# Two sublayer ends rebuilt inside PSUM, the modulation split in three, and the last projection turned to rows

## The edit

- **Out and mlp_out.** The eight products stay in the eight banks. Only the first is copied (`first`). DVE scales each in its bank, and PE adds x to the bank with a matmul by the identity (`add_x`). `h_hi`, `h_lo` and the squares are read from the banks; ACT copies x back to SBUF later, among the tiles that follow. POOL adds six squares of eight, and PE takes the last one itself (`last_squares`).
- **The mlp norm.** It is not applied to `ff` any more. Its effect on the eps of the next norm is put into a matrix `floor`, whose sum is added to the squares. The squares of x for it are made during the mlp tiles.
- **Next tile ahead.** The two halves of the second tile behind each norm are rounded and split before the norm's root, and the first tile's products are issued chunk by chunk as `h_lo` comes (`product3_part`). The tiles mlp_in and qk use two banks in turn.
- **Modulation.** The `w_ada` pieces are spread over 76 tiles: three in four of the mlp_in tiles, then all but four of the next 44, up to the last pool_in tile. Two of the six vectors are summed at the end of mlp_out, the others in the attention. `acc` isn't cleared; the first piece overwrites.
- **V by rows.** In the v tiles g is the stationary operand, and 512 columns of the tile move: 12 matmuls a tile for 24. The result lies by tokens. x is transposed and g2 spread over rows during the v tiles, and the last norm is a sum along the row (ACT's accumulator). There is one more load (`final`, 512 KB).

The diff, cut to its core:

```diff
+ADA_AFTER = [n for n in range(32) if n % 4 != 3] + [n for n in range(32, 76) if not 36 <= n < 40]
...
+        def product3_part(out, j, c, h_rest):
+            if c % (DC // 2) == 0:
+                nc.tensor.wait_ge(*rest_at(j, c // (DC // 2)))
+            nc.tensor.wait_ge(h_rest, c + 1)
+            step = add_parts(out, tile_parts(j, c), h_parts(c), c == 0, c == DC - 1)
+            if c % (DC // 2) == DC // 2 - 1:
                 step.then_inc(tile_used, 1)
...
+        def last_squares(bank, added, squared, last, first=True):
+            nc.tensor.wait_ge(sumsq_added, added)
+            mm(banks[bank][:, 0:T], ones, sumsq[:, :], start=first, stop=False)
+            nc.tensor.wait_ge(*squared)
+            mm(banks[bank][:, 0:T], ones, last, start=False, stop=True).then_inc(norm_summed, 1)
+
+        def add_x(c, ready):
+            nc.tensor.wait_ge(*ready)
+            mm(banks[c][:, 0:T], ident, xT[:, c, :], start=False, stop=True, skip_group_check=True).then_inc(res_added, 1)
+
+        nc.tensor.wait_ge(out_copied, 1)
+        last_squares(0, DC - 2, (out_squared, DC), square[:, RING - 1, :])
+
...
+        lag = 3
+        nc.tensor.wait_ge(norm_root, 2)
+        mm(banks[0][:, 0:T], ident, xT[:, 0, :], start=True, stop=False)
+        nc.tensor.wait_ge(res_scaled, 1)
+        mm(banks[0][:, 0:T], ident, first[:, :], start=False, stop=True).then_inc(res_added, 1)
+        for c in range(1, DC + lag):
+            if c < DC:
+                add_x(c, (res_scaled, c + 1))
+            if c == lag:
+                nc.tensor.wait_ge(x_copied, 1)
+            if c >= lag:
+                product3_part(banks[0][:, 0:T], base, c - lag, mlp_h_rest)
+        for n in range(1, FF // P):
+            if n == 1:
+                nc.tensor.wait_ge(x_copied, 2)
+            else:
+                nc.tensor.wait_ge(relu_ready, n - 1)
+            product3(banks[n % 2][:, 0:T], base + n, h_parts)
         base = STREAM["mlp_out"]
-        nc.tensor.wait_ge(ff_rest, FF // P)
-        nc.tensor.wait_ge(norm_root, 2)
+        nc.tensor.wait_ge(x_copied, DC)
         for i in range(DC):
-            if i >= 2:
-                nc.tensor.wait_ge(out_copied, DC + i - 1)
+            if i < 2:
+                nc.tensor.wait_ge(relu_ready, FF // P - 1 + i)
             for k in range(RING):
-                product3(banks[4 + i % 2][:, 0:T], base + i * RING + k, lambda c: (ff_hi[:, k * DC + c, :], ff_lo[:, k * DC + c, :]),
+                if i == 0:
+                    nc.tensor.wait_ge(ff_rest, (k + 1) * DC)
+                if 4 * i + k == 6:
+                    nc.tensor.wait_ge(out_copied, 2)
+                    nc.tensor.wait_ge(sumsq_ready, 2)
+                    mm(banks[0][:, 0:T], ones, scratch2[:, 0, :], start=True, stop=True).then_inc(norm_summed, 1)
+                product3(banks[i][:, 0:T], base + i * RING + k, lambda c: (ff_hi[:, k * DC + c, :], ff_lo[:, k * DC + c, :]),
                          first=k == 0, last=k == RING - 1)
...
+        def mod_sums(bank, at, n):
+            for k in range(DC):
+                m = n * DC + k
+                step = mm(banks[bank][:, at + k:at + k + 1], acc[:, chunk(m)], ones[:, 0:1], start=True, stop=True)
+            step.then_inc(mod_summed, 1)
+
+        nc.tensor.wait_ge(floor_ready, 1)
+        mm(banks[0][:, 0:T], ones, floor[:, :], start=True, stop=False)
+        last_squares(0, 2 * (DC - 2), (out_squared, 2 * DC), square[:, RING - 1, :], first=False)
         nc.tensor.wait_ge(norm_root, 3)
-        norm_sum(5)
-        nc.tensor.wait_ge(ada_added, 2 * DC * RING)
-        for n in range(N_MOD * DC):
-            step = mm(banks[6][:, n:n + 1], acc[:, chunk(n)], ones[:, 0:1], start=True, stop=True)
-        step.then_inc(mod_summed, 1)
-        nc.tensor.wait_ge(out_squared, 2 * DC)
+        nc.tensor.wait_ge(ada_added, DC * RING)
+        mod_sums(0, T, 1)
+        for c in range(1, DC):
+            add_x(c, (res_scaled, DC + c + 1))
+            if c == RING + 1:
+                nc.tensor.wait_ge(mod_ready, 1)
+            if c > RING:
+                nc.tensor.wait_ge(x_squared2, DC + c)
+                mm(banks[0][:, 0:T], ones, relu[:, c - 1 - RING, :], start=c == RING + 1, stop=False)
+        last_squares(0, 2 * (DC - 2) + RING - 1, (x_squared2, 2 * DC), relu[:, RING - 1, :], first=False)
+        mod_sums(1, T, 0)
...
+            product3_part(banks[0][:, 0:T], base, c, att_h_rest)
+        for n in range(1, DC):
+            if n == 1:
+                nc.tensor.wait_ge(x_copied, DC + 1)
+            else:
+                nc.tensor.wait_ge(qk_copied, n - 1)
+            product3(banks[n % 2][:, 0:T], base + n, h_parts)
...
+        nc.tensor.wait_ge(ada_added, 2 * DC * RING)
+        nc.tensor.wait_ge(att_biased, 6)
+        mod_sums(2, 0, 2)
+        mod_sums(2, DC, 3)
         nc.tensor.wait_ge(probs_copied, 4)
         attend(1)
         nc.tensor.wait_ge(att_divided, 2)
-        nc.tensor.wait_ge(att_biased, 6)
-        transpose_probs(0, (2, 3))
+        transpose_probs(0, (3, 4))
+        mod_sums(5, 0, 4)
+        mod_sums(5, DC, 5)
         nc.tensor.wait_ge(probs_copied, 6)
         attend(0)
...
+        def turn_rows(t, n):
+            for k in range(4):
+                step = nc.tensor.transpose(banks[2 * t + n][:, chunk(k)], xT[:, 4 * n + k, chunk(t)], ident)
+            step.then_inc(rows_turned, 1)
+
+        def spread_gain(n):
+            nc.tensor.wait_ge(mod_ready, 5)
+            nc.tensor.wait_ge(rows_copied, n + 1)
+            for k in range(4):
+                step = mm(banks[n][:, chunk(k)], ones, diagonals[:, 4 * n + k, :], start=True, stop=True)
+            step.then_inc(rows_turned, 1)
...
-            for part in range(2):
-                nc.tensor.wait_ge(*rest_at(j, part))
-                for c in range(part * DC // 2, (part + 1) * DC // 2):
-                    step = add_parts(banks[4 + c // 2][:, (c % 2) * T:(c % 2 + 1) * T], tile_parts(j, c),
-                                     (g_hi[:, n % 2, :], g_lo[:, n % 2, :]), n == 0 and c % 2 == 0,
-                                     n == NKEYS - 1 and c % 2 == 1, skip=True)
-                step.then_inc(tile_used, 1)
-        nc.tensor.wait_ge(u_gelu, NKEYS)
-        for c in range(DC):
-            nc.tensor.wait_ge(final_squared, c + 1)
-            mm(banks[0][:, 0:T], ones, acts[:, 2 * DC + c % RING, :], start=c == 0, stop=c == DC - 1).then_inc(final_used, 1)
+            if n == NKEYS - 1:
+                nc.tensor.wait_ge(*rest_at(j, 1))
+                order = [(t, part) for t in range(TT) for part in range(2)]
+            else:
+                order = [(t, part) for part in range(2) for t in range(TT)]
+            for t, part in order:
+                if t == 0:
+                    nc.tensor.wait_ge(*rest_at(j, part))
+                step = add_parts(banks[4 + 2 * t + part][:, :], (g_hi[:, n % 2, chunk(t)], g_lo[:, n % 2, chunk(t)]),
+                                 (w_hi[:, j % 2, half(part)], w_lo[:, j % 2, half(part)]), n == 0, n == NKEYS - 1)
+                if part == 1 if n == NKEYS - 1 else t == 1:
+                    step.then_inc(tile_used, 1)
+            if 8 <= n < 12:
+                turn_rows((n - 8) // 2, n % 2)
+            if 16 <= n < 18:
+                spread_gain(n - 16)
 
...
+            if n == DC - 1:
+                round_half(base + DC + 1, 0)
+            square_out(n, used_at(base + n), 0)
+            if n == 0:
+                nc.scalar.copy(first[:, :], banks[0][:, 0:T]).then_inc(out_copied, 1)
+        round_half(base + DC + 1, 1)
...
+        def scale_y(c, name):
+            y = banks[c][:, 0:T] if c else first[:, :]
+            stt(y, y, col(name, c), rstd[:, :], ALU.mult, ALU.mult).then_inc(res_scaled, 1)
...
+            if n == 12:
+                for c in range(DC):
+                    step = ts(diagonals[:, c, :], ident, modulation(5, c), None, ALU.mult)
+                step.then_inc(mod_ready, 1)
```

More of the change, by code:

```diff
@@ L126, in build @@
     xT = sb("xT", [DC, T])
+    with ExitStack() as last:
+        x_rows = sb("x_rows", [TT, D], last)
+        gain_row, final_row = sb("gain_row", [D], last), sb("final_row", [D], last)
     h_hi, h_lo = sb("h_hi", [DC, T], dt=F32R), sb("h_lo", [DC, T], dt=F32R)
@@ L171, in build @@
         acc = sb("acc", [N_MOD * D], two)
-        sc = sb("silu_c", [DC], two)
-        relu = sb("relu", [RING, T], two)
-        rstd_sq = sb("rstd_sq", [T], two)
     with ExitStack() as three:
@@ L836, in scalar_program @@
         act(cv[:, 12:20, :], cv[:, 12:20, :], ACT.Silu).then_inc(qk_silu, 1)
+        act(sc[:, :], col("c", 0, DC), ACT.Silu).then_inc(silu_ready, 1)
         round_tile(base + 2)
@@ L896, in scalar_program, with square_out @@
             nc.scalar.copy(h_hi[:, 2 * b:2 * b + 2, :], mixT[:, 2 * b:2 * b + 2, :]).then_inc(out_h_rounded, 1)
+        def square_out(n, used, before):
+            nc.scalar.wait_ge(tile_used, used)
+            if n >= RING:
```

(42 more changed lines are left out.)

350 lines of the change are left out of this document (188 added, 162 removed).

## The computation

```
mix = concat(y_m, y_h) @ w_out                      # 8 weight tiles "out"
x   = x + rms_norm(mix, norm_mix_post)
hm  = rms_norm(x, norm_mlp_pre)
ff  = square(relu(hm @ w_mlp_in)) @ w_mlp_out       # 32 tiles "mlp_in", 32 "mlp_out"
x   = x + rms_norm(ff, norm_mlp_post)
mod = silu(c) @ w_ada + b_ada                       # 6 vectors of 1024: sh1 sc1 g1 sh2 sc2 g2
h   = rmsnorm(x, norm1_g) * (1 + sc1) + sh1
q, k, v, u = split(h @ w_in)                        # 8 tiles "qk", 4 "pool_in", 4 "value2"
x   = x + g1 * (concat(attention(q, k, v), pool(u)) @ w_out)      # 8 tiles "out2"
h2  = rmsnorm(x, norm2_g) * (1 + sc2) + sh2
q   = h2 @ w_q                                      # 16 tiles "peer_q"
x   = x + g2 * sum over 16384 experts of gate * gelu(u_e . h2) * v_e  # 128 u tiles, 128 v tiles
out = rmsnorm(x, final_g)
```

## The kernel as it stood

| | us |
|---|---|
| median of 3 runs (1525.64 to 1531.46) | 1529.61 |
| the profiled execution | 1529.28 |
| its span, first to last instruction | 1528.0 |

### Profiler output for the unedited kernel

How to read it: one execution, slowest core, us unless ns; L and a number is a source line. 1 busy time by engine, 2 the same in 40 slices (tenths; PEclk the granted TensorE clock), 3 DMA queues, 4 the chain that set the end, 5 groups by cost and what they waited for, 6 DMA issues and landing times.

```text
span 1528.0 us, 26868 instructions
## 1 busy us (share of the span) xinstructions
PE 1406.2 (92%) x10540; PEld 1321.6 (86%) x10540; DVE 1044.0 (68%) x1998; ACT 830.1 (54%) x1825; POOL 237.9 (16%) x210
## 2 busy tenths in 40 slices
PE   5969976789999887799998999999999999999997
PEld 5944543689999886799998899999999999999997
DVE  6844665568878456646999777888875566556555
ACT  4641312567644155445444788888875554455453
POOL 1000000310000100105997322222210000000000
PEclk9987977889999699899999999999999999999999
DMA  7520000289899153355565344454455555656663
GB/s 261 182 82 1 28 14 14 70 276 322 295 316 320 56 194 90 111 161 150 176 180 166 113 151 144 147 151 142 151 152 179 180 183 186 185 180 183 187 183 111
DMA packets 68170, 243.37 MB, mean 159 GB/s; under 512 B 7658, under 2 KB 7978, under 8 KB 67596
## 3 DMA queue, kind: packets, MB, share of 16 engines
q1 hardware_dynamic: 66960, 234.91, 49.2%
q10 hardware_dynamic: 780, 4.25, 0.8%
q0 software_dynamic: 304, 2.49, 0.4%
HBM read 240.57 MB, written 1.05 MB: 158 GB/s over the span
## 4 chain that ended last, share of the span: by engine, by line
PE 76%; DVE 17%; ACT 3%; DMA 1%; issue 1%; POOL 1%; ACTq 0%; DVEq 0%
PE bank L368 21%; PE bank L369 21%; PE bank L370 21%; PE bank L733 4%; DVE bank L1492 2%; DVE w_lo L1088 2%; PE bank L612 1%; PE bank L488 1%; DVE acts L1440 1%; PE bank L460 1%; DMA ring<-in_tiles 1%; DVE acts L1470 1%; DVE rstd L1093 1%; DVE parts L1230 1%; DVE bank L1496 1%
## 5 line engine op out<-in xcount | busy, mean ns | idle before, releaser
L1088 DVE TENSOR_TENSOR w_lo<-ring,w_hi 128x512 fp32r<-128x512 f32 x702 | 488.7, 736 | 176.2 <-ACT w_hi L788 163.2
L368 PE MATMUL bank<-h_hi,w_hi 128*128 128x256 f32 x1824 | 533.4, 292 | 36.2 <-DVE h_lo L1343 12.9
L369 PE MATMUL bank<-h_lo,w_hi 128*128 128x256 f32 x1824 | 523.7, 287 | 0.0
L370 PE MATMUL bank<-h_hi,w_lo 128*128 128x256 f32 x1824 | 523.1, 287 | 0.0
L788 ACT CAST w_hi<-ring 128x512 fp32r<-128x512 f32 x792 | 452.5, 617 | 69.8 <-PE bank L370 40.9
L368 PEld LDWEIGHTS bank<-h_hi,w_hi 128*128 128x128 f32 x1824 | 357.4, 196 | 46.9 <-issue 23.0
L369 PEld LDWEIGHTS bank<-h_lo,w_hi 128*128 128x128 f32 x1824 | 358.1, 196 | 0.1
L370 PEld LDWEIGHTS bank<-h_hi,w_lo 128*128 128x128 f32 x1824 | 357.6, 196 | 0.0
L368 PE MATMUL bank<-g_hi,w_hi 128*128 128x256 f32 x1024 | 289.9, 283 | 0.5 <-DVE w_lo L1088 0.4
L369 PE MATMUL bank<-g_lo,w_hi 128*128 128x256 f32 x1024 | 289.8, 283 | 0.0
L370 PE MATMUL bank<-g_hi,w_lo 128*128 128x256 f32 x1024 | 289.8, 283 | 0.0
(11 more groups left out here) (268 smaller groups left out, 1607.4 us busy)
## 6 DMA issues: line engine op xcount, KB each, us to landing
ring<-in_tiles SPq DMA_DIRECT2D x140, 512.0 KB, 4.2
ring<-in_experts_u SPq DMA_DIRECT2D x128, 512.0 KB, 3.6
ring<-in_experts_v SPq DMA_DIRECT2D x128, 512.0 KB, 4.2
ada_w<-in_w_ada SPq DMA_DIRECT2D x64, 384.0 KB, 4.6
...
```

What stands on the lines that cost most here:

```text
L368: mm(out, weight[0], moving[0], start=start, stop=False, skip_group_check=skip)
L369: mm(out, weight[0], moving[1], start=False, stop=False, skip_group_check=skip)
L370: return mm(out, weight[1], moving[0], start=False, stop=stop, skip_group_check=skip)
L1088: tt(w_lo[:, j % 2, half(n)], ring[:, j % RING, half(n)], w_hi[:, j % 2, half(n)], ALU.subtract).then_inc(rest_by_vector, 1)
```

## Timing with the edit

New time over old: 0.976, so faster.

The changed kernel takes 1491.88 us (median of 4, 1491.07 to 1495.81), the kernel before 1530.44 in the same rounds: a ratio of 0.976 with a 95% interval of 0.973 to 0.979, 38.6 us less. The forecast was 1486, 43.7 less.

The account below looks back on a forecast made before the run. PE bounds the long stretches (v, mlp_out); around norms a chain through ACT, DVE and PE does. Stage terms sum to -43.7: 1529.3 - 43.7 + 0.3 = 1486 us; forecast and first two rivals lie within 1472 to 1505.

Parts of the forecast that it names:

- the two norms: Last out product to second mlp_in tile, -14.9 us, and mlp_out to the end of the first qk tile, -17.0 us.
- The 5.41 us of the earlier trace rows: Between out and mlp_in: DVE's wait for POOL to clear `acc`, counted among the waits that the change removes.
- of what held it nothing is left: Second mlp_in tile: no second reciprocal (1.75), no buffer clearing (5.41), no split behind them (5.60); it ends 2.88 after the first.
- The attention: 32 one-column sums move here, partly hidden by PE's wait for `pT`: +6.5 us (+4 to +13).
- Rival 1: Lower clock level stays around the sums: norms bring -11 and -12, attention +12, v's feed 2 more; 1503 us, chance 0.20.
- Qk and pool_in: Twelve `w_ada` pieces now come among these tiles, where the ring was late once already: +1 us (0 to +4).
- v: V by rows, 12 matmuls of 512 columns a tile, transposes and feed included: -14.5 us (-12 to -17).
- 0.228 each, so 12 make 2.736: V by rows: step time from 20 steps of the value tiles, against 2.886 a tile before; 19.1 us less over 128 tiles.
- Rival 3: Time goes by columns, so the v tile stays at 2.88 and v loses 4.6 us: 1505 us, chance 0.05.
- mlp_out: Mlp_in and mlp_out together -1.8 us (-3.3 to +4), from the first mlp_out tile's 1.79 wait and the slow clock behind it.
- 0.9 was charged: Mlp_in tiles: cost of ACT's copies of x and squares with two banks instead of four, 0.9 us.

Follow-up runs that it names:

- Run 8: The kernel before, without POOL's clearing of `acc` and without DVE's wait for it: 1529.48 us, ratio 0.999 to the kernel before.
- run 2: The changed kernel with the `w_ada` pieces behind the 64 mlp tiles and all 48 sums at the end of mlp_out: 1502.79 us, ratio 0.980 to the kernel before.
- run 3: The changed kernel with v by columns again (24 matmuls of 256 columns) and the old end: 1486.65 us, ratio 0.972 to the kernel before.
- Run 6: The kernel before with 32 bytes put ahead of `w_hi` and 32 behind the small buffers: 1509.75 us, ratio 0.985 to the kernel before.
- run 5: The changed kernel with 32 bytes put ahead of the buffers of g: 1490.17 us, v 362.84; its theory compared operand beginnings modulo 64 bytes.
- 12: The changed kernel with sums placed where PE waits, v by columns, the old end and 32 bytes ahead of w: 1475.52 us, ratio 0.965 to the kernel before.

## Looking back

### Why the prediction was right, and where it was wrong

**Right in sign and size: the two norms.** They hold 32.7 us, and each came within 1 us of its term. Both sums were worked out as a chain from the last product, with PE's and DVE's loads beside it. Behind mlp_out the eight sums cost 0.244 and not the 0.427 of the earlier trace rows, since PE came there at the full clock; that was inside the range of the term, and hidden by the reciprocal anyway: what the twelve matmuls behind them waited for was DVE's first scaled bank.

**The 5.41 us of the earlier trace rows were no term of their own.** The step "of what held it nothing is left" is right, but three things held the second tile at once: the clearing, the split behind it, and the queue of SP, which the prediction doesn't name. Run 8 took one away and won 0.7. In the changed kernel none is left (SP no longer waits for silu(c)): the second tile ends 2.9 behind the first instead of 11.1, which is 8.2 of the 14.8; the other 6.6 are the shorter chain up to the first tile. No run takes SP's wait away alone.

**The attention: mechanism right.** +6.5 was forecast, 3.7 to 5.5 is what the runs give; the profiled execution has 8.5 with 3 us of lower clock. Rival 1 (the lower level around the sums) is true there in part; its prices for the two norms (-11 and -12) didn't come.

**Qk and pool_in: near by luck.** +1 was forecast for the twelve pieces and +1.6 came, but without them it was +1.9 (run 2).

**Wrong: v.** The step that failed is "0.228 each, so 12 make 2.736". Taken from 20 steps, it held for those 20 and for no tile of v. Rival 3, "a column costs what it costs", to which I gave 0.05, is nearly what happened: 512 columns cost 0.2333 and 256 in run 3 0.1168, half of it. Against the columns of run 3 v by rows is 3.5 us longer, with the end 2.4. The Trainium skill ("TensorE: Matmul & The Clock Gate", section "Back-to-back issue gap") has 2.5 ns of a step beside the columns' own time; these two steps agree that hardly anything in them is fixed, but they are 116.8 and 233.3 ns, where the page's formula gives 109.2 and 215.8 (an estimate). The 6.7 us that v nevertheless won are a gain of 10.1 (369.4 to 359.3, by the faster step) less this 3.5.

**Wrong for the same reason: mlp_out.** I put its gain to the wait at its first tile. The stage went from 95.60 to 90.37 us: 768 steps at 0.1167 instead of 0.120 are 2.5 of these 5.2; the wait of 1.79 and the lower clock behind it gave the rest. (The mlp_in tiles got 1.1 longer, for which 0.9 was charged.) So about 12.6 of the 38.6 us come with the faster steps, which the forecast didn't contain. Run 6, which moved addresses and nothing else, shows 6.8 of the 10.1 in v; where the other 3.3 come from stays open. That the total was near is luck in this part: a gain counted that wasn't there (v by rows) stood in for one that was not seen. This adds up the faster step first and rows second. If 0.227 held for v by rows with the addresses as before, the other order would make rows the gain and the addresses a loss; no run shows it.

**Shown, and open.** Shown: a shift of w by 32 bytes and of ff and g by 64, in the kernel before, changes the steps of all stages (run 6), in both directions; for the stages of h, which didn't move, it is w's shift alone. All steps seen agree with run 5's theory when 128 is put in place of 64, a rule that was found after the runs and that none of them forecast: where moving and stationary operand begin alike modulo 128 bytes, a matmul takes its columns and 32 cycles of 2.4 GHz (0.120 for 256, 0.227 for 512); where they don't, 0.1167 to 0.1185 for 256 and 0.2333 for 512. Modulo 64 doesn't fit, by run 5. That v by rows would reach 0.227 with g and w alike modulo 128 was not tried; by these steps it would be 1536 x 0.0067 = 10 us less than 362.8, an estimate. Why the beginnings matter stays open, and so does the 0.1167 against 0.1185, which the operands' addresses don't settle (runs 6 and 12).
